# Expert layer: token rows of the slots fetched from DRAM by computed row numbers instead of one-hot products

## The edit

The one-hot matrix is now multiplied with a column of token numbers, which gives for every slot the number of its token (`find_rows`); VectorE keeps these as integers, GpSimd fetches the rows from a copy of `HN` in DRAM by an indirect DMA, and TensorE turns the fetched rows (`turn_rows`) four or five steps later. The first expert's gather stays as it was, and so do those in the loop. The rows for the loop's first pass are found and turned during the last expert's steps. The load of the final gain, which waits for the last `up`, goes behind the loop's loads in the queue of SyncE. The pairs (1, 5) and (2, 6) change places. Some small tables share memory that is no longer used.

```diff
-GROUPS = ((0, 3), (1, 5), (2, 6), (4,))
+GROUPS = ((0, 3), (2, 6), (1, 5), (4,))
...
+                sp.dma_start(TOKEN[:], io["token_number"]).then_inc(loaded, 16)
...
-                sp.wait_ge(up_done, N)
-                sp.dma_start(FG, ...final_g...).then_inc(gain_in, 16)
                 sp.wait_ge(items_set, 1)
                 with sp.Fori(0, items) as e:
...
                         load_panel(sp, expert, c, kind, FIRST_LATE + n % LR, late_in[n % LR])
+                sp.wait_ge(up_done, N)
+                sp.dma_start(FG, ...final_g...).then_inc(gain_in, 16)
...
                 gp.wait_ge(cleared, CLEARED)
+                gp.wait_ge(router.hn_out, 6)
+                for t in range(3):
+                    n = P if t < 2 else NS
+                    gp.dma_start(hn_rows[t * P:t * P + n, :], HN[0:n, t, :]).then_inc(hn_written, 16)
+                gp.wait_ge(hn_written, 48)
+
+                def fetch(q):
+                    gp.wait_ge(rows_set, q + 1)
+                    ge(gp, gathered, q + 1 if q else 0)
+                    for a, (first, n) in enumerate(slots_in(q)[1]):
+                        gp.indirect_dma_start(out=HG[0:n, a, :], out_offset=None, in_=hn_rows[:, :],
+                                              in_offset=bass.IndirectOffsetOnAxis(ap=SLOT_ROWS[0:n, q, a:a + 1], axis=0)).then_inc(rows_in, 16)
+
+                fetch(0)
                 for g in range(NG):
+                    fetch(g + 1)
                     gp.wait_ge(y_done, begins[g + 1])
...
-                    gather(g % 2, 0, FIRST if g == 0 else slots_of(g)).then_inc(gathered, 1)
-
-                def gather_second():
-                    pe.wait_ge(sl_set, 2)
-                    pe.wait_ge(xe_out, 4)
-                    gather(0, FIRST, slots_of(0) - FIRST).then_inc(gathered, 1)
+                    base, tiles = slots_in(q)
+                    for a, (first, n) in enumerate(tiles):
+                        for t in range(3):
+                            rows = P if t < 2 else NS
+                            mm = pe.matmul(PS[0:n, 4, a:a + 1], SL[0:rows, t, base + first:base + first + n], TOKEN[0:rows, t:t + 1],
+                                           start=(t == 0), stop=(t == 2))
+                    mm.then_inc(rows_found, 1)
+
+                def turn_rows(q):
+
+                    pe.wait_ge(rows_in, LANDED[q])
+                    per = 2 if q < NG else KT
+                    for a, (first, n) in enumerate(slots_in(q)[1]):
+                        for k in range(KT):
+                            at_col = k % per * (512 // per) + first
+                            mm = pe.transpose(PS[:, 4 + k // per, at_col:at_col + n], HG[0:n, a, k * P:(k + 1) * P], ident[0:n, 0:n])
+                    mm.then_inc(gathered if q < NG else late_gathered, 1)
...
                 def extras(i):
-                    for g in range(NG - 1):
+                    if i == 2:
+                        find_rows(0)
+                    if i == 6:
+                        turn_rows(0)
+                    for g in range(NG):
                         if i == begins[g] + 8:
-                            gather_group(g + 1)
-                    if i == 3:
-                        gather_second()
+                            find_rows(g + 1)
+                        if i == begins[g] + 13:
+                            turn_rows(g + 1)
...
-                    if i == N - 2:
-                        pe.wait_ge(xe_out, 20)
-                        gather_late(1)
...
+                def keep_rows(q):
+
+                    dve.wait_ge(rows_found, q + 1)
+                    for a, (first, n) in enumerate(slots_in(q)[1]):
+                        last = dve.tensor_copy(SLOT_ROWS[0:n, q, a:a + 1], PS[0:n, 4, a:a + 1])
+                    last.then_inc(rows_set, 1)
```

More of the change, by code:

```diff
@@ L2075, in pe @@
         def pe(self, pe):
-            pe.wait_ge(self.loaded, 96)
+            pe.wait_ge(self.loaded, 112)
             for k in range(KT):
@@ L2122, in positions @@
             chain.link(dve.memset(LG[:], 0.0))
-            dve.wait_ge(self.loaded, 96)
+            dve.wait_ge(self.loaded, 112)
             dve.wait_ge(self.logits_mm, 1)
@@ L2199, in moe_phase @@
         HN, XT = sb("HN", [P, 3, D]), sb("XT", [P, 3, D])
-        RW, TIE2, BEFORE = sb("RW", [P, KT, NE]), sb("TIE2", [P, 64]), sb("BEFORE", [P, P])
+        RW, TIE2, BEFORE = sb("RW", [P, KT, NE]), SPREAD[:, 3, 0:64], SPREAD[:, 2, :]
         RING = sb("moe_ring", [P, R, 4, 2, 512])
@@ L2204, in moe_phase @@
         Y = sb("moe_Y", [P, 2, WIDE // UNIT, 256])
-        SL = sb("moe_SL", [P, 2, 3, WIDE])
+        SL = sb("moe_SL", [P, 3, WIDE])
         SIL, HID, HT = sb("moe_silu", [P, 2, P]), sb("moe_hid", [P, 2, P]), sb("moe_HT", [P, 2, P])
@@ L2208, in moe_phase @@
         FL, FS, FB = sb("m_flags", [P, NE, NFLAG]), sb("m_flags_sum", [P, NE * NFLAG]), sb("m_before", [P, NE * NFLAG])
-        PICK, PROD = sb("m_pick", [P, MORE, NE * NFLAG]), sb("m_prod", [P, MORE, NE * NFLAG])
+        PICK, PROD = SPREAD[:, 0:2, :].rearrange("p a (b f) -> p (a b) f", f=NE * NFLAG), CT[:]
+        assert NE * NFLAG == 32 and MORE == KT
         FIELD = sb("m_field", [P, NE, NFLAG])
@@ L2214, in moe_phase @@
         SHIFT = sb("m_shift", [P, NE])
+        HG, TOKEN, SLOT_ROWS = sb("moe_HG", [P, 2, D]), sb("moe_token", [P, 3]), sb("moe_slot_rows", [P, len(GROUPS) + 1, 2], I32)
         PAIR, IDX, GT = sb("m_pair", [P, 3, 2]), sb("m_rows", [P, 3, 2], I32), sb("m_pair_gates", [P, 3, 2])
@@ L2221, in moe_phase @@
         SS = sb("m_sum", [P, 3])
+        hn_rows = nc.dram_tensor("moe_hn_rows", (TOK, D), F32).ap()
         rows_of = nc.dram_tensor("moe_rows", (UNIT * sum(CAPS) + EXTRA * MORE, D), F32).ap()
@@ L2228, in moe_phase @@
         late_sl, late_gathered, late_xe, gain_in, all_written, who_in, zeroed, cleared = (sem("moe_late_" + n) for n in ("sl", "gathered", "xe", "gain_in", "all_written", "who_in", "zeroed", "cleared"))
+        hn_written, rows_found, rows_set, rows_in = (sem("moe_" + n) for n in ("hn_written", "rows_found", "rows_set", "rows_in"))
         NCHUNK = -(-DFF // 512)
@@ L2287, in slots_of, with slots_in @@
             return sum(CAPS[s] for s in GROUPS[g]) * UNIT
+        def slots_in(q):
+            first = FIRST if q == 0 else 0
+            n = EXTRA if q == NG else slots_of(q) - first
+            return first, [(a, min(P, n - a)) for a in range(0, n, P)]
+        LANDED = list(np.cumsum([16 * len(slots_in(q)[1]) for q in range(NG + 1)]))
+        LANDED = [int(n) for n in LANDED]
         def load_panel(sp, expert, c, kind, slot, semaphore):
@@ L2335, in _ @@
                     load_panel(sp, experts[s], c, kind, n % R, panel_in[n % R])
-                sp.wait_ge(up_done, N)
-                sp.dma_start(FG, io["vectors"][VOFF["final_g"]:VOFF["final_g"] + KT, :].rearrange("k p -> (k p)").unsqueeze(0)
-                             .broadcast_to([P, D])).then_inc(gain_in, 16)
                 sp.wait_ge(items_set, 1)
@@ L2347, in _ @@
                         load_panel(sp, expert, c, kind, FIRST_LATE + n % LR, late_in[n % LR])
+                sp.wait_ge(up_done, N)
+                sp.dma_start(FG, io["vectors"][VOFF["final_g"]:VOFF["final_g"] + KT, :].rearrange("k p -> (k p)").unsqueeze(0)
+                             .broadcast_to([P, D])).then_inc(gain_in, 16)
                 for t in range(2):
@@ L2438, in down, with gather @@
                     mm.then_inc(down_done, 1)
-                def gather(buf, first, n, per=2):
+                def gather(first, n, per=2):
                     for k in range(KT):
@@ L2445, in gather, with gather_first @@
                             mm = pe.matmul(PS[:, 4 + k // per, k % per * (512 // per):k % per * (512 // per) + n], HN[0:rows, t, k * P:(k + 1) * P],
-                                           SL[0:rows, buf, t, first:first + n], start=(t == 0), stop=(t == 2))
+                                           SL[0:rows, t, first:first + n], start=(t == 0), stop=(t == 2))
                     return mm
[L2449 to L2452, removed]
-                    else:
-                        pe.wait_ge(xe_out, 4 * (g + 1))
-                    if g == 2:
+                def gather_first():
+                    pe.wait_ge(sl_set, 1)
+                    pe.wait_ge(router.hn_out, 6)
+                    gather(0, FIRST).then_inc(gathered, 1)
@@ L2456, in gather_group, with find_rows @@
+                def find_rows(q):
+                    if q < NG:
+                        pe.wait_ge(sl_set, q + 2)
+                    else:
+                        pe.wait_ge(late_sl, 1)
+                    pe.wait_ge(xe_out, 4 * (q + 1))
+                    if q == 2:
                         pe.wait_ge(xt_out, 6)
-                    if g == 3:
+                    if q == 3:
                         pe.wait_ge(g2_out, 4)
-                    gather(g % 2, 0, FIRST if g == 0 else slots_of(g)).then_inc(gathered, 1)
```

(34 more changed lines are left out.)

## What the kernel has to compute

```python
D_MODEL, D_FF, N_EXPERTS, TOP_K = 1024, 2816, 8, 2
h = adaLN_rmsnorm(x)                        # (320, 1024)
logits = h @ router_w                       # (320, 8)
# each token goes to its two best experts, gates: softmax over the two
# for expert e and its tokens:
y_e = (silu(h @ w1[e]) * (h @ w3[e])) @ w2[e]
y = x + ada_gate * (gate_1 * y_e1 + gate_2 * y_e2)
out = rmsnorm(y, final_g)
```

## Baseline

| what | us |
|---|---|
| median of 3 runs | 2371.94 (2360.09 to 2373.01) |
| the profiled execution | 2370.07, span 2368.6 |
| TensorE matmuls busy, whole span | 2071.5 (87%) |
| `up` matmuls of the expert stage (line 2416) | 295.4 + 206.0 |
| `down` matmuls of the expert stage (line 2436) | 264.0 |
| gather matmuls (line 2445), 336 of them | 67.2 |
| TensorE waiting for panels in `up`, from 1450 us on | 19.1, 7 times |

### Profiler output for the unedited kernel

How to read it: one execution, slowest core, us unless ns; L and a number is a source line. 1 busy time by engine, 2 the same in 40 slices (tenths; PEclk the granted TensorE clock), 3 DMA queues, 4 the chain that set the end, 5 groups by cost and what they waited for, 6 DMA issues and landing times. The chain is left out here.

```text
span 2368.6 us, 52730 instructions
## 1 busy us (share of the span) xinstructions
PE 2071.5 (87%) x22769; PEld 1391.3 (59%) x22769; DVE 564.4 (24%) x1208; ACT 385.8 (16%) x937; POOL 98.5 (4%) x185
## 2 busy tenths in 40 slices
PE   6979489788789999898797767899999999999975
PEld 4755355454367777666566755666766676665643
DVE  2023253353220000103255433211112111111103
ACT  2014233222110000102132211110111011010001
POOL 0000012112100000000000000000000000000001
PEclk9989699889899999997698668999999999999987
DMA  8339689999862241347321030968987979989794
GB/s 273 107 118 359 174 259 345 271 300 322 257 225 98 80 145 51 107 154 252 89 70 32 13 93 20 378 263 338 377 321 279 346 288 353 350 331 408 267 402 162
DMA packets 286396, 537.47 MB, mean 227 GB/s; under 512 B 31045, under 2 KB 78082, under 8 KB 286172
## 3 DMA queue, kind: packets, MB, share of 16 engines
q1 hardware_dynamic: 272198, 491.50, 59.0%
q0 software_dynamic: 12960, 41.43, 5.0%
q10 hardware_dynamic: 1014, 1.27, 0.2%
HBM read 520.70 MB, written 13.44 MB: 226 GB/s over the span
## 5 line engine op out<-in xcount | busy, mean ns | idle before, releaser
L2416 PE MATMUL PS<-moe_ring,moe_X 128*32 128x256 f32 (+1 forms) x5376 | 295.4, 368 | 22.0 <-DMA moe_ring<-in_moe_w 16.7
L2436 PE MATMUL PS<-moe_ring,moe_HT 128*32 128x256 f32 x4224 | 264.0, 382 | 4.0 <-issue 2.7
L2416 PEld LDWEIGHTS PS<-moe_ring,moe_X 128*32 128x32 f32 x5376 | 181.1, 112 | 122.0 <-issue 19.2
L415 PE MATMUL PS<-H,w_ring 128*128 128x320 f32 x768 | 215.6, 443 | 17.1 <-DMA w_ring<-in_w_out_even 6.7
L2416 PE MATMUL PS<-moe_ring,H 128*32 128x256 f32 (+1 forms) x3840 | 206.0, 363 | 6.6 <-issue 4.2
L415 PEld LDWEIGHTS PS<-H,w_ring 128*128 128x128 f32 x768 | 149.2, 195 | 80.5 <-DMA w_ring<-in_w_out_even 6.8
L1137 PE MATMUL PS<-H,ffn_ring 128*128 128x320 f32 x704 | 191.6, 435 | 3.5 <-ACT H L240 3.5
L833 PE MATMUL PS<-ident,KV 128*128 128x128 f32 x832 | 123.3, 312 | 72.8 <-DMA KV<-in_cache_win_kv 24.9
L2436 PEld LDWEIGHTS PS<-moe_ring,moe_HT 128*32 128x32 f32 x4224 | 143.6, 111 | 69.7 <-issue 8.2
L2416 PEld LDWEIGHTS PS<-moe_ring,H 128*32 128x32 f32 x3840 | 126.1, 110 | 75.8 <-issue 7.1
L1137 PEld LDWEIGHTS PS<-H,ffn_ring 128*128 128x128 f32 x704 | 134.8, 192 | 60.1 <-issue 4.7
(11 more groups left out here) (470 smaller groups left out, 1935.8 us busy)
## 6 DMA issues: line engine op xcount, KB each, us to landing
moe_ring<-in_moe_w SPq DMA_DIRECT2D x168, 1024.0 KB, 10.4
moe_ring<-in_moe_w SPq DMA_DIRECT2D x40, 2048.0 KB, 15.6
ada_ring<-in_ada_w SPq DMA_DIRECT2D x24, 2048.0 KB, 15.3
KV<-in_cache_win_kv SPq DMA_DIRECT2D x128, 256.0 KB, 8.5
KV<-in_cache_moba_kv POOLq DMA_DIRECT2D x128, 256.0 KB, 6.4
KV<-in_cache_moba_kv SPq DMA_DIRECT2D x128, 256.0 KB, 8.3
ffn_ring<-in_ffn_w SPq DMA_DIRECT2D x14, 2048.0 KB, 12.8
moe_ring<-in_moe_w SPq DMA_DIRECT2D x32, 512.0 KB, 7.5
```

Of the source, the lines that this page charges most:

```text
L415: last = pe.matmul(PS[0:width, banks[g % B], 0:TOK], RING[:, n % R, k, m:m + width], rhs[:, k, :], start=(k == 0), stop=(k == KT - 1))
L2416: mm = pe.matmul(PS[32 * j:32 * j + 32, i % 2, 0:2 * w].rearrange("p (a n) -> p a n", a=2), X[:, k, UNIT * u:UNIT * (u + 1)], RING[:, slot ...
L2436: mm = pe.matmul(PS[32 * g:32 * g + 32, 3, 0:256], HT[:, i % 2, 32 * j:32 * j + 32], rows[:, 256 * g:256 * (g + 1)], start=(j == 0), stop= ...
```

## Measured

The kernel now needs 1.6% less time.

| | us |
|---|---|
| before, median of 4 runs | 2368.8 (2360.09 to 2373.01) |
| after, median of 4 runs | 2329.78 (2327.72 to 2332.63) |
| ratio, 95% interval | 0.9842 (0.9808 to 0.9875) |
| span of the profiled execution after | 2327.3 (before 2368.6: 41.3 less) |

The page of the kernel after: the span, TensorE's busy time, and the DMA share in 40 slices.

What follows compares the result with a forecast made beforehand. TensorE was taken as the limit nearly everywhere in the expert stage, with the loop after it fed by DMA. Gains of 27 and 7 us less 8 us for panel waits and a small load gave 26 us: 2344 us, range 2328 to 2360.

Steps and rivals of the forecast that it cites:

- Gathers replaced: Static expert steps: gathers of 39.2 us become about 10 us, the loop's first moves in at 1.7 us; net 27 us earlier.
- The loop's loads two steps earlier: Loop after the static steps: its first two panels may start two small steps earlier, a gain of about 7 us.
- The gather ahead of the loop: End of the static steps: the 10.54 us gather for the loop's first pass was hidden behind the loop's loads.
- More waits for panels: Static steps: faster steps with the same bytes, and about 4 MB more for rows, bring waits put at 7 us.
- The strongest way to lose: Static steps: fetched rows, queued behind panels, come late; TensorE stands some 10 us at five turns, 50 us, about 2395 us.
- a later first product: Start of the expert stage: one more small load costs up to 1 us.

## Review

### Why the prediction was right, and 14 us too slow

The main cause: the gathers by one-hot products cost TensorE 39.2 us between the steps of a stage in which TensorE set the pace (its matmuls filled 211.4 of 215 us of the first pair before), and finding the row numbers and turning fetched rows costs it 9.25 us in the same places. With the two other parts of the change made and the one-hot gathers kept, the kernel took 2359.77 us, 0.9953 (0.9929 to 0.9977) of the time before; with the fetch as well it is 0.9842 (0.9808 to 0.9875). From the first expert product to the loop's first load the two differ by 29.15 us in the traces.

The forecast was 2344 us, between 2328 and 2360; 2329.78 us was measured, 1.8 us inside the range's fast end.

- Gathers replaced, forecast 27 us net: right. The five replacements were put at 11.7 us and take 10.4 us; net 28.8 us. The estimate came from a row of the chain of waits of before (16 transposes, 1.90 us); 16 of the new ones took 1.66 and 1.69 us.
- The loop's loads two steps earlier, forecast 7 us: right in kind, 9.2 us in size. The loads had waited not only for two steps (7.2 us) but also behind the issue of the gain's load and the reading of the loop's count, 2.0 us. With the gain's load put back ahead of them, the loop's first load moved from 7.2 us before the end of the last first-stage product to 2.0 us behind it; the span grew by 11.1 us, and the kernel took 2346.93 us, 0.9893 (0.9864 to 0.9922) of the time before. In the traces of all six kernels (before, changed and four variants) the last sum comes 98.9 to 99.8 us after the loop's first load: the loop is paced by its weights, and its start decides the end.
- The gather ahead of the loop, forecast as hidden behind these loads: right. With it put back the kernel took 2327.46 us, 0.9814 (0.9785 to 0.9844) of the time before, although TensorE spent 10.03 us on it.
- More waits for panels, forecast as a loss of 7 us: this is the term that was wrong. In the unrolled (static) steps, which the change makes faster, TensorE waited 1.0 us for a panel, once, against 2.4 us before, once. The forecast read 0.88 busy and 336 GB/s as little room; that was what the steps asked for, not what DMA could give. In the first pair the changed kernel draws 372 GB/s at a DMA share of 0.97, against 333 at 0.88 before. The share of 0.97 suggests that little room is left, and no run here shows what happens past it. The Trainium skill, "DMA: Bandwidth & Descriptors", section "Where 436 GB/s comes from", puts the HBM side of one core at about 358 GB/s, half of what a stack of memory gives to the two cores that share it, and says that this side binds for transfers from HBM. The trace does not agree for this program on one core: it moved 372 GB/s over 200 us. Whether the neighbouring core moved anything then is not on record.
- The strongest way to lose, rows landing behind the panels in the queue: it did not come. The seven fetches landed after 7.0 to 10.7 us, and their transposes began 20.7 us or more behind the issue, without a wait for them. The Trainium skill, the same page, section "Queues, rings and completion order", says that each DMA engine takes turns between its queues packet by packet. The landing times fit this without showing it: halves of panels issued from the other queue took 10.1 us at the median, and the rows took 8.2 us.
- The new order of the pairs was not in the sum. With the old order put back the ratio to the kernel before was 0.9835 (0.9799 to 0.9872), the same as 0.9842 within the intervals.

The trace's 41.3 us are thus 28.8 for the gathers, 9.2 for the loads and -1.1 for a later first product (1 us was forecast); the other 4.4 us lie nearly all in the static steps. Against the forecast sum of 26 us that makes some 15 us more: 7 for the waits that did not come, 2.2 for the loads, 1.8 for the gathers, and 4.4 that no term of the forecast has.

What these 4.4 us are stays open. They are not the fetch: with the one-hot gathers kept and the two other parts of the change made, the time from the first expert product to the end of the last first-stage product was 719.6 us against 723.5 before, 4.0 us less already. The order of the pairs is part of it at most: with the old order put back these steps took 691.8 us against 690.4. Some 2.5 us lie at the change to the last expert (47.4 us before and 44.9 after for the same steps). And executions differ by as much: a kernel that differs from the changed one only behind these steps took 693.0 us for them.

### What to carry to other kernels

Where an engine sets the pace of a stage, price each thing in its stream by its piece of the chain of waits, and look for a slower path off that engine with room to finish: here a fetch of 8 us had 20.7 us. Where a loop is paced by loads, look at what stands ahead of its first load in the issuing queue; here a small load with a late wait, put ahead of the loop's, moved its first load by 9.2 us and the end with it. A DMA share below 1 while the engine hardly waits can be demand and not the limit: here 0.88 became 0.97 when the engine asked for more.

### What was not expected of the hardware

DMA held 372 GB/s over 200 us and 363 GB/s over 164 us, nearly all of it weights from HBM, with TensorE waiting no longer for panels in these steps than at 333 and 336 GB/s. The indirect fetches of 64 to 128 rows of 4 KB took GpSimd 0.97 us each to issue and landed in 8.2 us at the median beside this stream.
